# Two-layer hybrid decoder trunk on 8 cores: a timetable for each engine, the first two tiles side by side, weights cast by DMAs

**Profiler page.** The page is one execution under the profiler, slowest core; times in us unless marked ns, Lnnn a source line. Parts: engine busy times, 40 slices in busy tenths (PEclk is TensorE's granted clock), DMA queues, the critical chain, the costliest instruction groups (busy, mean ns, idle before and its releaser), DMA issues.

```text
span 3969.3 us, 51400 instructions; the slowest of 8 cores (3945.7 to 3969.3 us)
## 1 busy us (share of the span) xinstructions
PE 3470.3 (87%) x16776; PEld 1650.1 (42%) x16776; DVE 2349.3 (59%) x3786; ACT 1891.9 (48%) x3178; POOL 956.6 (24%) x1059
## 2 busy tenths in 40 slices
PE   4676788888889998999999898989898989899988
PEld 1232334433444444444444444444444434444444
DVE  3474565554566656565656565666566666666554
ACT  5543454434354445445454545454545454534543
POOL 0120253443313131213121212221212122222211
PEclk8898999998999999999999999999999999999999
DMA  6896667686645445554555445444554545455454
GB/s 180 260 303 203 208 217 211 206 268 219 209 141 167 146 146 157 158 151 148 143 169 156 145 143 170 152 146 149 165 165 133 159 144 165 129 161 178 134 152 138
DMA packets 376533, 684.22 MB, mean 172 GB/s; under 512 B 40016, under 2 KB 113872, under 8 KB 376272
## 3 DMA queue, kind: packets, MB, share of 16 engines
q1 hardware_dynamic: 375984, 679.88, 56.4%
q0 software_dynamic: 288, 1.05, 0.2%
HBM read 606.32 MB, written 75.50 MB: 172 GB/s over the span
## 4 chain that ended last, share of the span: by engine, by line
PE 58%; DVE 13%; ACT 9%; issue 9%; DMA 6%; POOL 5%; SPq 0%; POOLq 0%; ACTq 0%; DVEq 0%
PE PS L470 35%; PE PS L593 12%; PE PS L559 7%; DVE T L879 3%; DVE G L965 3%; DMA X<-wup_t 2%; DVE HA L816 2%; DVE U L957 2%; ACT SQ L676 1%; POOL WR L986 1%; POOL ACTB L1047 1%; PE PS L481 1%; PE PS L490 1%; ACT L682 1%; DVE X L869 1%
## 5 line engine op out<-in xcount | busy, mean ns | idle before, releaser
L470 PE MATMUL PS<-HB,WR 128*128 128x458 bf16 (+1 forms) x6768 | 1411.9, 363 | 51.7 <-DVE U L957 32.0
L470 PE MATMUL PS<-HA,WR 128*128 128x459 bf16 (+3 forms) x3888 | 875.0, 372 | 230.7 <-DVE Q L890 79.4
L470 PEld LDWEIGHTS PS<-HB,WR 128*128 128x128 bf16 x6768 | 668.2, 99 | 752.8 <-issue 81.4
L1047 POOL TENSOR_TENSOR ACTB<-G,U 128x456 bf16<-128x456 f32 (+1 forms) x432 | 501.8, 1167 | 1869.6 <-ACT G L787 1869.6
L957 DVE SCALAR_TENSOR_TENSOR U<-PS,V,U 128x456 f32<-128x456 f32 (+1 forms) x864 | 591.8, 685 | 604.0 <-ACT U L776 603.8
L593 PE MATMUL PS<-ACTB,WR 128*128 128x456 bf16 (+1 forms) x3456 | 737.5, 366 | 30.2 <-POOL WR L986 13.3
L965 DVE SCALAR_TENSOR_TENSOR G<-PS,V,G 128x456 f32<-128x456 f32 (+1 forms) x864 | 592.2, 685 | 254.0 <-ACT G L780 252.5
L470 PEld LDWEIGHTS PS<-HA,WR 128*128 128x128 bf16 x3888 | 380.4, 101 | 670.7 <-DVE Q L890 99.2
L776 ACT ACTIVATE U<-PS,V 128x456 f32<-128x456 f32 (+1 forms) x432 | 275.5, 638 | 718.8 <-PE PS L470 683.8
L593 PEld LDWEIGHTS PS<-ACTB,WR 128*128 128x128 bf16 x3456 | 345.2, 100 | 383.0 <-issue 74.6
L780 ACT ACTIVATE G<-PS,V 128x456 f32<-128x456 f32 (+1 forms) x432 | 276.4, 640 | 328.7 <-PE PS L470 328.5
(11 more groups left out here) (71 smaller groups left out, 2329.4 us busy)
## 6 DMA issues: line engine op xcount, KB each, us to landing
WR<-wup_b SPq DMA_DIRECT2D x768, 256.0 KB, 2.9
WR<-win_b SPq DMA_DIRECT2D x448, 256.0 KB, 2.9
WR<-wdn_b SPq DMA_DIRECT2D x256, 256.0 KB, 2.9
X<-wup_t SPq DMA_DIRECT2D x96, 512.0 KB, 6.2
WR<-wout_b SPq DMA_DIRECT2D x128, 256.0 KB, 3.0
WR<-wdn_b SPq DMA_DIRECT2D x256, 128.0 KB, 2.5
X<-win_t SPq DMA_DIRECT2D x56, 512.0 KB, 5.7
wup_b<-WR SPq DMA_DIRECT2D x96, 256.0 KB, 6.6
```

Of the source, the lines that this page charges most:

```text
L470: ins = pe.matmul(PS[b][:, 0:cn], lhsT=wt[:, k * 128:(k + 1) * 128], rhs=src[:, k, c0:c0 + cn], start=(k == 0), stop=(k == KD - 1))
L1047: ins = g.tensor_tensor(out=ACTB[:, u % NACT, 0:w], in0=G[:, u % NGU, 0:w], in1=U[:, u % NGU, 0:w], op=ALU.mult)
```

**Old kernel.**

| what | value |
|---|---|
| time, median of 3 (lowest to highest) | 3959.89 us (3958.16 to 3962.21) |
| the profiled execution: slowest core's span | 3969.3 us (other cores from 3945.7) |
| mean granted TensorE clock, dies 0 and 1 | 0.954, 0.955 |
| PE busy, matmuls | 3470.3 us (87%), 16776 |
| DVE, ACT, POOL busy | 2349.3 (59%), 1891.9 (48%), 956.6 us (24%) |
| matmuls that fall from 0 to 600 us, from 600 to 1000 us, after 3600 us | 1759, 1590, 1669 |
| chain of waits: PE, DVE, ACT, issue, DMA, POOL | 58, 13, 9, 9, 6, 5% |
| HBM traffic | 606 MB read, 76 MB written, 172 GB/s |

**Reference program.**

```python
for l in range(2):                                   # x: (8, 4096, 1024) float32
    z = rms_norm(x, norm1_g[l]) @ w_in[l]            # 1024 -> 3584
    lru_x, lru_gate, sc_b, sc_c, sc_x = split(z)     # 1024, 1024, 512, 512, 512
    lru_x = causal_dwconv4(lru_x) + b
    r, i = sigmoid(blockdiag(lru_x, wa) + ba), sigmoid(blockdiag(lru_x, wx) + bx)
    log_a = -8 * r * softplus(-lam)
    h[t] = exp(log_a[t]) * h[t-1] + sqrt(-expm1(2*log_a[t])) * (i*lru_x)[t]
    y = concat(h * gelu(lru_gate), sc_b * causal_dwconv3(sc_c * sc_x))
    x = x + y @ w_out[l]                             # 1536 -> 1024
    u = causal_dwconv3(rms_norm(x, norm2_g[l]) @ w_up[l])   # 1024 -> 6144
    gate, up = split(u)
    x = x + (gelu(gate) * up) @ w_down[l]            # 3072 -> 1024
return rms_norm(x, final_g)
```

**Modification.**

- Layer 0 is run for all tiles, then layer 1; x goes to an internal tensor in between. A slot holds the mixer of one (layer, tile) and the whole feed-forward part of the one before; there are 18 slots. The first slot holds the mixers of tiles 0 and 1 side by side, on the same weight pieces, and the second the feed-forward parts of both with the mixer of tile 2.
- The orders of PE, ACT, DVE and POOL come each from a table of intended times; PSUM banks are given out by it, all eight to everyone.
- The down projection goes in three thirds of eight matmuls, each added into X by itself (24 additions of a tile in place of 8).
- The squares of a norm are summed by POOL in groups of four, and two matmuls take the rest (before: eight).
- Float32 weights are cast by DMAs that POOL issues, straight into the ring (now eleven buffers); layer 1's go from memory to memory in 28 DMAs of 2 MB (float32 side) spread over later slots.
- M has eight places, CT two, HB two; x and weights lie contiguously in memory.

```diff
-NSLOT = 12
-NACT = 36
+NWR = 11
+NACT = 24
+NM = 8
+PHASES = [(0, 1)] + [(u,) for u in range(2, NU)]
+NSLOT = len(PHASES) + 1
+FIRST_LEN, SECOND_LEN, SLOT_LEN, LAST_LEN = 155.0, 295.0, 178.0, 125.0
...
+def ffn_places(s):
...
+    return dict(up=lambda j: 8.5 + 7.0 * j if j < 8 else 68.0 + 6.7 * (j - 8),
+                dn=lambda q, m: (69.0 + 2.6 * m, 130.0 + 5.0 * m, 181.0 + 2.2 * m)[q])
...
+def timetable():
...
+                for j in range(8):
+                    t = base + m["lru"](j) + 1.55 * h
+                    at("PE", t, "lru", u, j)
+                    at("ACT", t + 1.7, "tap3", u, j)
+                    at("DVE", t + 2.3, "conv", u, j)
+                    at("ACT", t + 5.6, "xcb", u, j)
+                    at("PE", t + 8.2, "bd", u, j)
+                    at("ACT", t + 9.0, "tanh", u, j)
+                    at("DVE", t + 10.4, "q", u, j)
...
+def psum_banks(rows):
...
+    def take(key, t, group, release):
+        b = min(group, key=lambda k: free[k])
...
+        free[b] = when[release]
...
+                if kind in ("mm1", "mm2", "mmf"):
...
+                    for half in range(2):
+                        ins = pe.matmul(PS[b][:, 0:w], lhsT=ONES[:], rhs=SQB[:, half, 0:w],
+                                        start=(half == 0), stop=(half == 1))
+                        ins._wait_ge(s_pool_ad, 6 * n + 3 * half + 3)
...
-                    for k in range(12 * half, 12 * half + 12):
...
+                    for k in range(8):
+                        ins = pe.matmul(PS[b][:, 0:w], lhsT=wt[:, k * 128:(k + 1) * 128],
+                                        rhs=ACTB[:, no[("act", u, 8 * q + k)] % NACT, 0:w], start=(k == 0), stop=(k == 7))
...
+                elif kind == "dna":
+                    m = i % 8
...
+                    ins = v.tensor_tensor(out=xm, in0=PS[bank[("dn", u, i)]][:, 0:w], in1=xm, op=ALU.add)
...
+                if kind == "cast":
...
+                    g.dma_start(out=WR[:, n % NWR, :], in_=w_f[piece_rows(n), :]).then_inc(s_wc[n % NWR], 16)
+                    continue
+                if kind == "cast1":
+                    r = (NPIECE + CHUNK * u) * 128
+                    g.dma_start(out=w_b[r:r + CHUNK * 128, :], in_=w_f[r:r + CHUNK * 128, :]).then_inc(s_c[u // 4], 16)
...
+                if kind in ("ad1", "ad2", "adf"):
...
+                    ins = g.tensor_tensor(out=dst, in0=acc, in1=SQF[:, (0, 1, 2, 1)[k], 0:w], op=ALU.add)
```

More of the change, by code:

```diff
@@ L28 @@
 WMAX = 456
-NSLOT = 12
-NSTG = 3
+NT = (SEQ + WMAX - 1) // WMAX
+NU = DEPTH * NT
 NX = 4
-NACT = 36
+NWR = 11
+NT3 = 4
 NGU = 4
-CAST_AHEAD = 6
-LOAD_AHEAD = 10
-OUT_K = (8, 9, 10, 11, 0, 1, 2, 3, 4, 5, 6, 7)
+NACT = 24
+NM = 8
+BELOW_ONE = 1.0 - 2.0 ** -24
+P_OUT = N_IN
+P_UP = P_OUT + 12
+P_DN = P_UP + N_UP
+NPIECE = P_DN + 24
+CHUNK = 4
 V_G1 = 0
@@ new lines, in psum_banks @@
+def psum_banks(rows):
+    when = {(k, u, i): t for e in rows for t, k, u, i in rows[e]}
+    free = [-100.0 + 0.01 * k for k in range(8)]
+    bank, slack = {}, {}
+    def take(key, t, group, release):
+        b = min(group, key=lambda k: free[k])
+        bank[key] = b
+        slack[key] = t - free[b]
+        free[b] = when[release]
+    for t, kind, u, i in rows["PE"]:
+        group = range(8)
+        if kind == "bd":
+            take(("bda", u, i), t, group, ("tanh", u, i))
+            take(("bdx", u, i), t, group, ("q", u, i))
+        elif kind == "sc":
+            take((kind, u, i), t, group, (("cs", "sct", "ysc")[i % 3], u, i // 3))
+        else:
+            last = {"lru": ("conv", u, i), "gate": ("y", u, i), "out": ("outa", u, i), "u": ("ut", u, i), "g": ("gt", u, i),
+                    "dn": ("dna", u, i), "mm1": ("rs1", u, 0), "mm2": ("nm2", u, 7), "mmf": ("nmf", u, 7)}[kind]
+            take((kind, u, i), t, group, last)
+    return bank, slack
@@ new lines, in build_program, with pieces_of @@
+def build_program(S=SEQ, W=WMAX):
+    nc = bass.Bass("TRN2", target_bir_lowering=False, dynamic_dma_scratch_size=2048)
+    widths = [min(W, S - s0) for s0 in range(0, S, W)]
+    NV = DEPTH * NVL + 8
+    GF = DEPTH * NVL
+    assert len(widths) == NT
+    x_t = nc.dram_tensor("x_t", [NT * 128, KD * W], F32, kind="ExternalInput").ap()
+    w_f = nc.dram_tensor("w_f", [DEPTH * NPIECE * 128, 1024], F32, kind="ExternalInput").ap()
+    bd_f = nc.dram_tensor("bd_f", [128, DEPTH * 16 * 128], F32, kind="ExternalInput").ap()
+    vecs = nc.dram_tensor("vecs", [128, NV], F32, kind="ExternalInput").ap()
+    out_t = nc.dram_tensor("out_t", [NT * 128, KD * W], F32, kind="ExternalOutput").ap()
+    w_b = nc.dram_tensor("w_b", [DEPTH * NPIECE * 128, 1024], BF16, kind="Internal").ap()
+    x_m = nc.dram_tensor("x_m", [NT * 128, KD * W], F32, kind="Internal").ap()
+    layer = lambda u: u // NT
+    tile = lambda u: u % NT
+    width = lambda u: widths[u % NT]
+    phase_of = {u: p for p, units in enumerate(PHASES) for u in units}
+    rows = timetable()
+    order = {e: [r[1:] for r in rows[e]] for e in rows}
+    no = {}
+    for e in order:
+        seen = {}
+        for step in order[e]:
+            no[step] = seen.get(step[0], 0)
+            seen[step[0]] = no[step] + 1
+    count = lambda *step: no[step] + 1
+    norms = [(kind[2], u) for kind, u, i in order["PE"] if kind[:2] == "mm"]
+    norm_no = {key: n for n, key in enumerate(norms)}
+    assert norms == [(k[2], u) for k, u, i in order["ACT"] if k in ("sq1", "sq2", "sqf") and i == 7]
+    assert norms == [(k[2], u) for k, u, i in order["ACT"] if k in ("rs1", "rs2", "rsf")]
+    assert norms == [(k[2], u) for k, u, i in order["POOL"] if k in ("ad1", "ad2", "adf") and i == 7]
+    for kinds in (("lru", "tap3", "conv", "xcb", "bd", "tanh", "q"), ("exp", "sqa", "cl", "qm"), ("gate", "gel", "scan", "y"),
+                  ("out", "outa"), ("cs", "scm", "ct", "sct", "ysc"), ("u", "uev", "ut", "g", "gev", "gt", "ge", "act"),
+                  ("dn", "dna")):
+        seqs = [[st[1:] for e in order for st in order[e] if st[0] == k] for k in kinds]
+        assert all(q == seqs[0] for q in seqs), kinds
+    def pieces_of(kind, u, i):
@@ L241, in build_program @@
[L241 to L262 removed]
+    loads = []
@@ new lines, in build_program @@
+    load_no = {}
+    freed_by = []
+    first_at, freed_at = [], []
+    for t, kind, u, i in rows["PE"]:
+        for pc in pieces_of(kind, u, i):
+            key = (phase_of[u], layer(u), pc)
+            if key not in load_no:
+                load_no[key] = len(loads)
+                loads.append(key)
+                freed_by.append(None)
+                first_at.append(t)
+                freed_at.append(None)
+            freed_by[load_no[key]] = (kind, u, i)
+            freed_at[load_no[key]] = t + 1.6
@@ new lines, in build_program @@
+    fresh = [key[0] == 0 for key in loads]
+    stored = [0] * NWR
+    store_count = {}
+    load_count = {}
+    arrived = [[0] * NWR, [0] * NWR]
+    for n in range(len(loads)):
+        arrived[fresh[n]][n % NWR] += 16
+        load_count[n] = arrived[fresh[n]][n % NWR]
+        if fresh[n]:
+            stored[n % NWR] += 16
+            store_count[n] = stored[n % NWR]
+    ready_at = [freed_at[n - NWR] if n >= NWR else -57.0 + 2.4 * n if n < 3 else -50.2 + 0.7 * n for n in range(len(loads))]
@@ new lines, in build_program @@
+    for n in range(1, len(loads)):
+        ready_at[n] = max(ready_at[n], ready_at[n - 1] + 0.01)
+    sp_rows = []
+    for n in range(len(loads)):
+        if fresh[n]:
+            rows["POOL"].append((ready_at[n], "cast", n, 0))
+            sp_rows.append((max(ready_at[n] + 7.0, first_at[n] - 2.0), "store_w", n))
+        else:
+            sp_rows.append((ready_at[n], "load_w", n))
+    chunks = NPIECE // CHUNK
+    for c in range(chunks):
+        rows["POOL"].append((slot_begin(2) + 40.0 + c * 38.0, "cast1", c, 0))
@@ new lines, in build_program @@
+    rows["POOL"].sort(key=lambda r: r[0])
+    order["POOL"] = [r[1:] for r in rows["POOL"]]
+    dna_at = {(u, i): t for t, kind, u, i in rows["DVE"] if kind == "dna"}
+    nmf_at = {(u, i): t for t, kind, u, i in rows["DVE"] if kind == "nmf"}
+    scan_at = {(u, i): t for t, kind, u, i in rows["DVE"] if kind == "scan"}
+    for u in range(NU):
+        if u < 3:
+            sp_rows.append((-59.0 + 0.1 * u if u < 2 else -30.0, "load_x", u))
+        elif u == 3:
+            sp_rows.append((scan_at[(1, 7)] + 3.0, "load_x", u))
+        else:
+            b = u - 4
+            done = dna_at[(b, 23)] if layer(b) == 0 else nmf_at[(b, 7)]
+            sp_rows.append((done + 10.0, "load_x", u))
+        done = dna_at[(u, 23)] if layer(u) == 0 else nmf_at[(u, 7)]
+        if u < NU - 1:
+            sp_rows.append((done + 1.0, "store_x", u))
@@ L264, in build_program @@
+    sp_rows.sort(key=lambda r: r[0])
+    bank, slack = psum_banks(rows)
+    t_place, t_before, t_last = [], [], {}
+    for n in range(8 * NU):
+        k = n % (NT3 + 2) if n < 16 else n % NT3
+        t_place.append(k)
```

(189 more changed lines are left out.)

1225 lines of the change are left out of this document (518 added, 707 removed), and 15 rows, old and new, of the table o.

**Predicted.** The prediction took TensorE to bound the kernel: 3960 less 234 (phases, norm sums included) and 187 (start) gives about 3540, and a possible 40 us from the clock makes 3500 us, range 3380 to 3650.

**After the run.** Change in run time: -11.9%.

| | before | after |
|---|---|---|
| time, median | 3961.05 us | 3496.26 us (3495.51 to 3497.31, 4 runs) |
| ratio | 1 | 0.8812, 95% interval 0.8769 to 0.8854 |
| profiled execution: slowest core's span | 3969.3 us | 3494.5 us |
| PE busy, matmuls | 3470.3 us, 16776 | 3278.9 us, 16506 |
| granted clock, dies 0 and 1 | 0.954, 0.955 | 0.983, 0.985 |

A forecast was written before the change was run, and what follows sets the result against it.

The forecast's parts named there:

- the gain of the middle: Middle of the run: 190 us per phase instead of 203, 234 us less over 18 phases, perhaps another 40 from the clock.
- that of the start: Start, up to 1000 us: two tiles per weight piece, so a loss near 80 us instead of 267, 187 less.
- three things: Middle phases: double CT, eight banks for all and an order for each engine together take about half of the short waits.
- half of the short waits: Middle phases: TensorE's short waits for VectorE and ScalarE, three kinds making 108 us in 2200, should fall by about half.
- a clock gain of 40 us: TensorE: being busier keeps its clock nearer 1.00, which may give another 40 us.
- The norm sums: 45 norm sums: six of eight matmuls go from each, 270 x 0.193 = 52 us.
- the 13 us per phase: Each of 18 phases: 190 us taken, 18 x 13 = 234 us less than before, norm sums included.
- forecast near 140 us per phase: VectorE: 16 more additions leave it near 140 us per phase, still under TensorE but a tighter partner.
- The danger that the prediction named: Phases: fixed orders, VectorE near 75% busy and delaying casts tie engines, 217 us per phase, about 3990 us; slower 0.04.

**Why the prediction was right, and where its steps were not.**

The prediction was 3500 us (3380 to 3650) and the kernel takes 3496 us. The total is met more closely than its terms, and that is luck: the gain of the middle was forecast 74 us too small (274 for 348) and that of the start 46 us too large (187 for 141), and the two errors nearly cancel.

**The main cause.** The largest part of the gain that was found is the rule for PSUM banks. Before, the mixer and the feed-forward part each took four banks in fixed turn, so a matmul group had to wait until VectorE and ScalarE were done with whatever lay in the bank whose turn it was. Letting every group take, of all eight, the bank that comes free first brought the kernel before from 3961 to 3747 us with nothing else changed; the ratio is 0.9437, nearly half of the change's 11.8%. From the other side, giving the mixer and the feed-forward part four banks each again, from the third slot of the changed kernel on and still by the one that is free first, cost 125 us. That speaks for the one pool of eight; what the choice of the bank that is free first adds to eight banks in plain turn was not measured. The prediction named this as one of three things (double buffer CT, eight banks, an order for each engine) and asked of all three that they take half of the short waits. The banks by themselves took away all the 108 us in 2200 of waits listed under CT, CS and Q, buffers that VectorE and ScalarE fill from a bank: the waits bore the names of the buffers, but were for the bank. A second CT by itself was not tried. The trace gives it little to win: from 1400 to 3300 us of the kernel before, ScalarE, which writes CT first, is never seen waiting for CT's last reader; all its idle time before that step is 2.4 us, for VectorE's work in PSUM.

**The middle.** Predicted was 190 us per phase in place of 203, and a clock gain of 40 us on top, 274 us in all for 18 phases. The traces say 185.2 in place of 203.9, and 348 us over the whole count of matmuls. The term was too small: half of the short waits were to go, and TensorE's idle time fell by two thirds, from 16.2 to 5.3 us per phase. Of the 18.7 us, 13.9 come with the banks alone. By kind, 10.9 are idle time, and the rest is 12 matmuls fewer and faster ones, 0.1964 us in place of 0.2022. That the granted clock would rise with a fuller TensorE held: 0.955 to 0.984 over the whole run, 0.98 to 0.99 in the middle. The latter is worth about 32 us in 18 phases (1% of 180 us each, an estimate as coarse as two digits of a clock), near the 40 predicted.

**The norm sums.** Two matmuls in place of eight for each sum were to save 52 us (270 matmuls at 0.193 us), counted inside the 13 us per phase. With eight put back in the changed kernel it took 33 us more. The idle time of the middle stretch was 48 us in place of 54, so a part of the matmuls probably filled time in which TensorE waits in any case. The two times, 3526 and 3533 us, lie above all of the changed kernel's, though the intervals of the ratios overlap, so the 33 us are rough.

**The start.** Predicted was a loss of 80 us in place of 267, 187 us won, because each weight piece now serves two tiles. The loss is 125 us in place of 266, 141 us won, and the reason given is wrong. With one tile in the first slot and 19 slots the kernel takes the same time, 3491 to 3509 us. What helped, as far as it was found, are the casts: moved into DMAs in the kernel before (all eight banks already open to everyone), without the staging buffer and up to ten pieces ahead in place of six, they brought 3747 to some 3667 us. That kernel stands 170 us behind the changed one. The norm sums account for some 33 us of them. The remaining 137 us, nearly a third of the whole gain, belong to what was not tried by itself, and how they divide stays open: the order of slots, in which layer 1's weights are no longer cast through the ring during the first 1000 us, the norm of the next mixer being taken earlier in the slot before it, the down projection in thirds, the numbers of buffers, the layout of x and weights, and the timetable. The counts put about 84 of the 170 us before 1000 us (413 matmuls fewer than the kernel with one tile in the first slot, at 0.203 us).

The cast in a DMA is what the Trainium skill, "DMA: Bandwidth & Descriptors", section "SWDGE vs HWDGE vs iDMA", allows to transfers issued from GpSimd alone. The changed kernel does issue them there, 140 DMAs, for which POOL shows 78 us of issuing, 0.55 us each; no run here issued a cast from another engine.

**VectorE.** It was forecast near 140 us per phase, and is: 1442 us of 1900, 140.6 us per phase. The danger that the prediction named (fixed orders and a fuller VectorE tie the engines together, 217 us per phase) did not come about: TensorE's idle time in the middle is 54 us of 1900.

**Short convolutions spread out.** That the new order of the mixer by itself feeds TensorE was the first explanation after the result, and it is refuted for this placement: with the short convolutions bunched behind the RG-LRU's, as before the change, the kernel takes 3489 us. Where the banks are divided as well, the bunched order takes 3577 us, 43 us less than the spread one; why stays open.

**What to carry to other kernels.**

Read a wait of TensorE by what the waiting matmul writes, not only by the name beside it: where the named tile was none of its operands, as CT, CS, Q and GU here, it waited for a bank. Try one pool of banks in which each group takes the one that comes free first in the planned order, in place of two pools in turn; in this kernel a rule of ten lines was worth 5.6%. And when a start is thin, take its parts away one at a time: here an elaborate one (two tiles side by side) brought nothing, and the plainer one (casts by DMAs, further ahead) about 80 us.

**What the runs showed of the hardware.**

A short wait can cost more than its length. In the kernel before, after the 3.69 us wait at 2421 us the next eight matmuls took 3.25 us where eight otherwise take 1.74. The windows there show the granted clock:

```profile
2414.00:2424.00 10.00, 6.99 (x36) 3.33 (x34) 0.95 (x2) 6.27 (x11) 1.36 (x2) 0.98 0.59 187
2424.00:2428.00 4.00, 3.33 (x9) 1.34 (x10) 1.71 (x3) 0.62 (x2) 2.07 (x4) 0.50 0.04 11
2428.00:2432.00 4.00, 4.00 (x16) 1.73 (x15) 0.50 (x1) 0.64 (x1) 0.00 (x0) 0.69 0.38 73
2432.00:2440.00 8.00, 7.16 (x37) 3.43 (x36) 4.00 (x7) 5.42 (x8) 2.27 (x4) 1.00 0.56 146
```

Memory-to-memory casts of 2 MB (28 of them, in the median 13.2 us from issue to landing) ran beside full slots. Ten were issued from 1000 to 1400 us, where the DMA share is 0.77: TensorE is busy 387.72 of 400 us, as much as in the middle, and waits 1.5 us for weights. Eleven were issued before 1000 us, and from 600 to 1000 us TensorE waits 7.8 us for weights; whether these casts are the reason was not tried.
